# Modulation row groups multiplied two at a time behind four projection blocks

## The edit

Groups 0 to 7 were multiplied one behind each of the blocks 3 to 10. They are now multiplied two behind each of the blocks 4, 7, 9 and 12. In the ring a step's weight quarters now stand ahead of its pairs (two transfers to a group), so that four pair transfers follow one another. The second and third quarter of panel 8 on VectorE move from steps 7 and 9 to steps 6 and 8, and `group_row` moves from VectorE's step 11 to step 13.

```diff
-        GROUP_AT = {g: g - 3 for g in range(3, 3 + KC)}
-        ROWS = {5: ((8, 0),), 7: ((8, 1),), 9: ((8, 2),), 10: ((8, 3),), 11: ((9, 0),), 12: ((9, 1), (9, 2)), 13: ((9, 3),)}
+        GROUP_AT = {4: (0, 1), 7: (2, 3), 9: (4, 5), 12: (6, 7)}
+        LAST_GROUP = max(GROUP_AT)
+        ROWS = {5: ((8, 0),), 6: ((8, 1),), 8: ((8, 2),), 10: ((8, 3),), 11: ((9, 0),), 12: ((9, 1), (9, 2)), 13: ((9, 3),)}
...
         ring = quarters("in", 0)
         for g in range(2, 3 * TB):
-            ring += [("pair", GROUP_AT[g], r) for r in range(2)] if g in GROUP_AT else []
             ring += SPLITS.get(g, [])
+            ring += [("pair", k, r) for k in GROUP_AT.get(g, ()) for r in range(2)]
             ring += [("mod", c, r) for c, r in ROWS.get(g, ())]
...
-                if g - 1 == 2 + KC:
+                if g - 1 == LAST_GROUP:
                     group_row()
...
                 z_rows(g)
-                if g in GROUP_AT:
-                    mod_group(GROUP_AT[g])
+                for k in GROUP_AT.get(g, ()):
+                    mod_group(k)
```

## What the kernel has to compute

```python
mod = jnp.einsum('nd,de->ne', jax.nn.silu(cond), w_mod) + b_mod        # 2 conds x 1024 @ 1024 x 6144
shift1, scale1, gate1, shift2, scale2, gate2 = jnp.split(mod, 6)
h   = rmsnorm(x, g_pre1) * (1 + scale1) + shift1
z   = h @ w_in                                                         # 640 x 1024 @ 1024 x 3072
q, k, v, B, C, u = split(z)
o   = concat(diff_attention(rope(q), rope(k), v), B * conv3(C * u)) @ w_o
x   = x + gate1 * rmsnorm(o, g_post1)
x   = x + gate2 * rmsnorm(hier_moe(rmsnorm(x, g_pre2) * (1 + scale2) + shift2), g_post2)
```

## Where the time went without the edit

| what | value |
|---|---|
| time, median of 3 runs (lowest, highest) | 664.06 us (663.89, 665.07) |
| the profiled execution's own time, and its span | 665.49 us, 663.7 us |
| TensorE (PE) busy | 637.4 us, 96% of the span |
| VectorE (DVE) busy | 508.9 us, 77% |
| ScalarE (ACT) busy | 402.5 us, 61% |
| chain that ended last | PE 84%, DVE 5%, DMA 4% |
| line 1861 (projection blocks 3 to 14) | 288 matmuls, 68.0 us busy, 0.0 us idle before them |

### Profiler output for the unedited kernel

One profiled execution on the slowest core, in us unless ns is written; L12 is line 12 of the kernel. 1 busy time (PEld: TensorE's weight loads), 2 busy tenths in 40 slices (PEclk: granted clock), 3 DMA queues, 4 the chain that ended last, 5 costly groups with the idle time before them and its releaser, 6 DMA issues.

```text
span 663.7 us, 11042 instructions
## 1 busy us (share of the span) xinstructions
PE 637.4 (96%) x3570; PEld 524.4 (79%) x3570; DVE 508.9 (77%) x749; ACT 402.5 (61%) x625; POOL 113.9 (17%) x183
## 2 busy tenths in 40 slices
PE   3999999999999999999999999999999999999992
PEld 0577767889999999888787888888888888888871
DVE  2666576767675767775779989898989898999984
ACT  5552212344545455663348688888888888888971
POOL 2041000165000000000014600000000000470341
PEclk9999999999999999999999999999999999999997
DMA  9975768549211244485498999999999999999767
GB/s 337 386 254 194 260 239 253 158 145 341 59 42 56 65 112 143 158 317 192 150 316 307 387 409 418 421 419 419 416 402 420 420 405 415 416 396 378 298 255 158
DMA packets 77275, 188.18 MB, mean 284 GB/s; under 512 B 7959, under 2 KB 29516, under 8 KB 77236
## 3 DMA queue, kind: packets, MB, share of 16 engines
q1 hardware_dynamic: 65408, 153.11, 62.4%
q0 software_dynamic: 7520, 22.49, 10.0%
q10 hardware_dynamic: 4310, 12.10, 4.5%
HBM read 166.13 MB, written 21.54 MB: 283 GB/s over the span
## 4 chain that ended last, share of the span: by engine, by line
PE 84%; DVE 5%; DMA 4%; SPq 2%; issue 1%; ACT 1%; POOL 1%; DVEq 0%; ACTq 0%; POOLq 0%
PE ps L2150 24%; PE ps L2170 12%; PE ps L1861 10%; PE ps L1885 8%; PE ps L1917 7%; PE ps L1889 5%; PE ps L1961 3%; PE ps L1938 3%; PE ps L1794 2%; PE ps L2126 2%; PE ps L1952 2%; SPq L469 2%; PE ps L1759 1%; DMA expert_rows<-catT_mem 1%; DMA qkv_mem<-in_w_mod 1%
## 5 line engine op out<-in xcount | busy, mean ns | idle before, releaser
L2150 PE MATMUL ps<-split_ring,split_rows 128*128 128x512 f32 x714 | 166.9, 392 | 0.0
L1507 DVE TENSOR_TENSOR split_ring<-qkv_mem,split_ring 128x1024 fp32r<-128x1024 f32 x123 | 142.7, 1220 | 23.1 <-ACT split_ring L992 23.1
L2150 PEld LDWEIGHTS ps<-split_ring,split_rows 128*128 128x128 f32 x714 | 132.7, 188 | 27.9 <-DVE split_rows L1590 0.4
L992 ACT CAST split_ring<-qkv_mem 128x1024 fp32r<-128x1024 f32 x123 | 120.1, 1052 | 9.2 <-ACT catT_mem L1097 9.2
L1885 PE MATMUL ps<-split_rows,split_ring 128*128 128x384 f32 x288 | 87.1, 349 | 0.0
L2170 PE MATMUL ps<-split_ring,split_rows 128*128 128x512 f32 x360 | 86.4, 395 | 0.0
L2170 PEld LDWEIGHTS ps<-split_ring,split_rows 128*128 128x128 f32 x360 | 66.6, 188 | 13.7
L1889 PE MATMUL ps<-split_rows,split_ring 128*128 128x256 f32 x288 | 77.0, 280 | 0.0
L1507 DVE TENSOR_TENSOR split_ring<-raw_ring,split_ring 128x1024 fp32r<-128x1024 f32 x64 | 74.3, 1220 | 0.0
L1861 PE MATMUL ps<-split_ring,split_rows 128*128 128x512 f32 x288 | 68.0, 393 | 0.0
L992 ACT CAST split_ring<-raw_ring 128x1024 fp32r<-128x1024 f32 x64 | 62.4, 1046 | 1.6 <-DMA raw_ring<-in_w_exp_up 1.6
(11 more groups left out here) (367 smaller groups left out, 892.9 us busy)
## 6 DMA issues: line engine op xcount, KB each, us to landing
qkv_mem<-in_w_exp_gate SPq DMA_DIRECT2D x64, 512.0 KB, 6.8
qkv_mem<-in_w_exp_up SPq DMA_DIRECT2D x60, 512.0 KB, 6.0
raw_ring<-in_w_exp_down SPq DMA_DIRECT2D x60, 512.0 KB, 6.6
raw_ring<-in_w_mod SPq DMA_DIRECT2D x26, 512.0 KB, 4.5
qkv_mem<-in_w_mod SPq DMA_DIRECT2D x32, 256.0 KB, 7.1
expert_rows<-catT_mem ACTq DMA_DIRECT2D x14, 512.0 KB, 6.6
expert_rows<-work POOLq DMA_DIRECT2D x26, 256.0 KB, 5.8
raw_ring<-in_w_in SPq DMA_DIRECT2D x12, 512.0 KB, 6.5
```

The lines of the kernel that those rows point to most:

```text
L992: nc.scalar.copy(moe_split(tile, j, r, 0), moe_raw(tile, j, r)).then_inc(S["hi"], 1)
L1507: tt(moe_split(tile, j, r, 1), moe_raw(tile, j, r), moe_split(tile, j, r, 0).bitcast(F32), ALU.subtract).then_inc(S["lo"], 1)
L2150: ins = mm(ps[:, j, :], rows[:, s, k * P:(k + 1) * P], moe_split(tile, j, k // 2, m)[:, (k % 2) * N:(k % 2 + 1) * N], start=(k == 0 and s ...
```

## A guess before measuring

The prediction took TensorE to bound this stretch, without idle. Stalls of 2.8 and 0.8 us plus a 1.6 us wait, less 0.4 us saved, gave 4.8 us lost: 669.0 us, range 666.2 to 672.5.

## Timing with the edit

The edit cost 0.72% of the run time.

The changed kernel took 669.35 us (median of 5 runs, 668.3 to 672.63) against 665.07 us before (5 runs, 663.89 to 669.18): ratio over all runs 1.0072 (95% interval 1.0046 to 1.0097), so slower by 0.7%, or 4.8 us. The profiled execution is the fastest of the five, 668.3 us, with a span of 666.5 us.

A forecast was written before the change was run, and what follows sets the result against it.

The forecast's parts named there:

- The stall behind block 4: TensorE behind block 4: last pair there at about 64.8 us, wanted near 62, a stall of about 2.8 us.
- The stall behind block 7: TensorE behind block 7: the same wait for a late pair as behind block 4, perhaps 0.6 us.
- Behind blocks 9 and 12: TensorE behind these two blocks: the same wait, together 0.2 us, as VectorE's steps are shorter there.
- The wait before the first scores: End of the stretch: VectorE's work ends at 18.0 us after block 12, TensorE arrives at about 16.4, waits 1.6 us.
- The saving by fewer switches between matmul shapes: TensorE, groups put together: at most one switch saved per pair, estimated 0.1 us, so 0.4 us over four pairs.
- That it reaches the end whole: After the first scores: everything later hangs on the tokens and TensorE's queue, so the whole 4.8 us reaches the end.
- The number 669.0: Whole kernel: forecast time in us with the 4.8 us loss carried to the end, range 666.2 to 672.5.
- The rival that four transfers slow each other: Pair transfers, rival from the follow-ups: four 512 KB transfers in a row slow each other, last lands late; no chance given.

## Review

### Why the prediction was right

The forecast was 669.0 us: 4.8 us lost by the first scores (attention's first matmuls, which follow the 15 projection blocks) and carried whole to the end. The measured median was 669.35 us, and the first scores came 5.06 us later, counted from block 3 (88.27 against 83.21 us). Main cause: four modulation transfers in a row fill the four-slot ring, so the last one starts only after VectorE has split the weight quarter ahead of it, and the multiplications behind block 12 free the slots of VectorE's last panel quarters so late that the work for the first scores, queued behind them, is late too. TensorE, which had no wait in this stretch before, loses 2.49 us behind block 4, 1.67 us behind block 7 and 1.76 us before the first scores, and pairing the groups gives back about 0.95 us: 4.97 of the 5.06 us. With two weight quarters split a step sooner and VectorE's queue turned round, groups still in pairs, the time was that of the kernel before: ratio 0.9994 (0.9978 to 1.0011), against 1.0072 (1.0046 to 1.0097) without these repairs. What each repair gives alone is read from one profile each; the timed runs do not separate them.

- **The stall behind block 4, forecast at 2.8 us**, was 2.49 us. The forecast had the split end near 60.4 us, and the last transfer was issued at 60.37. Two errors then partly cancel. The transfer was used 3.6 us after its issue, where 4.4 had been taken, so the forecast's way of counting, landing less the time at which TensorE wants it, would have given 2.0 us (64.0 less 62). But the half group that waits for it then runs alone for about 1 us, which was not priced. With that split moved one step sooner, and a second one for block 7, the version lost only 1.42 us in all in place of 5.06. The mechanism was right, the closeness of the size partly luck.
- **The stall behind block 7, put at "perhaps" 0.6 us without a working**, was 1.67 us, nearly three times as much. The idle row there says 0.64 us, but half a group that runs alone takes 1.05 us, as long as a whole one. Behind blocks 9 and 12, forecast at 0.2 us, nothing was lost.
- **The wait before the first scores, forecast at 1.6 us**, was 1.76 us. With only the last merge made, the wait was 1.71 us; with the reading of the groups' bank and the low halves of q and k ahead of the last panel quarter on VectorE, it was gone, and the scores came 2.0 us sooner. So the wait takes both: quarters that come late, and an order on VectorE that puts the scores' work behind all of them.
- **The saving by fewer switches between matmul shapes, forecast at 0.4 us**, was too small: with all waits removed, paired groups reached the first scores 0.95 us sooner than single ones, about 0.24 us for each pair of groups. The 0.1 us for a pair had been estimated from no row. In a second profile of the same version a late transfer behind block 7 took the gain back. The step was mis-sized, opposite to the one behind block 7; that the errors of the four terms nearly cancel in the sum is luck (block 4 by -0.31, blocks 7, 9 and 12 by +0.87, the first scores by +0.16, the saving by -0.55 us).
- **That it reaches the end whole** held: the additions of the last output rows start 5.2 us later. That the two profiled spans differ by only 2.8 us comes from the very end: the span ended 6.0 us after the last store was issued, and 8.2 us before the change.
- **The number 669.0** stands on the 664.06 us of the first timing (the sum gives 668.9). Timed beside the changed kernel, the kernel before took 665.07 us, so the medians differ by 4.3 us and the ratio gives 4.8. The loss was forecast well; that the absolute time came within 0.4 us is partly chance.
- **What the forecast left out**: the new ring order costs something without any merge. With single groups and weights ahead of pairs, TensorE waited 1.05 us behind block 10 and lost 2.09 us. In the changed kernel this slot pattern does not occur. Nor was the old order better for it: with the pairs ahead again the version lost 5.51 us, of which 3.74 us was the wait before the first scores.

The rival that four transfers slow each other is not what made the last one late here, since the four still run in a row when the split is moved, and nothing waits behind block 4. But landing times do vary, 4.0 us in the median of the whole stretch and 6.5 us around the late pair of the version with only the ring order changed, and one late transfer was enough to take the gain of the repaired version in one of its two profiles. What made these transfers slow was not tested.

### What to carry to other kernels

When several loads are put in a row into a ring of buffers, count back the ring's depth from the last one: it cannot start before that earlier buffer is used up, and what the consuming engine has to do first sets the date. Matmuls that share the array should be priced as a set: when one member comes late, the set's whole time is paid again behind the wait, so the loss is larger than the idle row. On an in-order engine with slack, put what the critical engine waits for ahead of work that is needed later; put into the kernel before it cost nothing (ratio 1.0003, 0.9991 to 1.0015), and in the changed kernel it took a wait of 1.76 us away.

### What the runs showed of the hardware

Four matmuls on separate groups of 32 columns cost no more than two: 1.06 us for the eight instructions of a full group, 1.05 us for the four of half a group that waited for its transfer. The Trainium skill, in "TensorE: Matmul & The Clock Gate", section "The mechanism" of its part on packing, says that tiles at different positions overlap in the array; these rows agree.

After some of the waits TensorE's granted clock fell to half, its 1.2 GHz level. The table by stage of the version with only the last merge, behind its wait of 1.71 us (columns: stretch, its length, busy us and instructions of PE, PEld, DVE, ACT and POOL, granted clock, DMA share, GB/s):

```profile
132.00:134.00 2.00, 0.29 (x4) 0.12 (x3) 1.97 (x6) 0.00 (x0) 1.35 (x3) 1.00 0.77 219
134.00:136.00 2.00, 2.00 (x17) 1.87 (x18) 1.13 (x7) 0.01 (x1) 0.66 (x2) 0.85 0.07 15
136.00:138.00 2.00, 2.00 (x9) 1.84 (x8) 0.69 (x1) 1.66 (x4) 0.00 (x0) 0.50 0.00 0
138.00:140.00 2.00, 2.00 (x13) 0.75 (x12) 0.40 (x1) 0.00 (x0) 0.00 (x0) 0.80 0.00 0
```

The same fall stood behind waits of 1.77, 1.97 and 3.74 us before the first scores in three other versions and behind one of 2.38 us in the stretch of the blocks, but not behind the 1.76 us of the changed kernel's profile. What it costs is seen from the first scores to the first rows gathered for the experts: 201.6 us before (131.85 to 333.4) and in the changed kernel (137.04 to 338.6), 203.1 us in the version with only the last merge (133.91 to 337.0), 1.5 us more. All four profiles with the fall behind the first scores take 203.0 to 203.1 us, the eight without it 201.4 to 201.6. So such a wait can cost nearly double. The Trainium skill, in "TensorE: Matmul & The Clock Gate", section "What's actually happening", says that the throttled clock is the default and activity releases it; the fall behind idle stretches agrees. The changed kernel's other four timed executions were not profiled; their mean granted clock, 0.993 to 0.994 against 0.995 in the profiled one, leaves it open whether they had it.
